# Down-projection additions two banks at a time, ahead of the fourth convolution

## The chip, the cores and the metric

The kernel runs on one core of one Trainium2 chip. The metric is the device time of one execution in microseconds (us). The core's engines run their own instruction streams and meet at semaphores: TensorE (PE, matmuls), VectorE (DVE), ScalarE (ACT), GpSimd (POOL) and SyncE (SP, which issues the loads).

## What is computed

One step of a hybrid decoder layer, for a prompt of 2048 tokens and for 8 sample tokens with cached state, all in float32. The part in question is the feed-forward network with a short causal convolution over time:

```python
xf = rmsnorm(x, P['norm_ffn'][l])
up = xf @ P['w_up'][l]
upc, ffn_new = causal_dwconv(up, ffn_prev, P['ffn_conv_w'][l])
u, gt = jnp.split(upc, 2, axis=-1)
x = x + (jax.nn.silu(gt) * u) @ P['w_down'][l]
```

D is 1024, the hidden width 2816, so `w_up` has 5632 columns and `w_down` 2816 rows. The convolution has three taps in each channel.

## The kernel before

The prompt goes through in four blocks of 512 tokens (b = 0 to 3), with features on the partitions. Every weight slab of 128x1024 is loaded by SP into one of two buffers `wraw`, split into a high part `whi` by ACT (`split_w`, L1108) and a low part `wlo` by POOL (L571), and each product is three matmuls: high by high, high by low, low by high. Activations are split likewise, the high part by ACT (`split_x`), the low part by DVE (`lo`, L1492).

The FFN of a block is a loop of 11 iterations (i = 0 to 10), each with four tiles of 128 hidden channels: a = 0 and 2 are the two `u` tiles, a = 1 and 3 their gates. The engines do, in program order:

- PE: `ffn_up(i)` (L875), four slabs of 24 matmuls into banks 0 to 3; then `ffn_down(i - 1)` (L882), two slabs (halves), each into banks 0, 1, 4, 5 (`DOWN_BANK`), six matmuls a bank. The second half uses the same four banks, so it waits until the sums of the first have been taken out of them. The loop ends with `ffn_up(10)`, `ffn_down(9)`, `ffn_down(10)`; a down product waits for `h_ready`, the low parts of the hidden tiles.
- ACT: `ffn_up` (L1241) follows each up slab, splits the next slab of that buffer and evicts the tile from its bank into `eb`; `ffn_silu` (L1295) applies silu to the two gates; then two weight splits behind the halves of the down product, and `ffn_hidden` (L1303), the high parts of the hidden tiles.
- POOL: the low part of each slab, then `carries` (L604), which puts the last two columns of the block before in front of the tile.
- DVE: `ffn_conv` (L1756), for each tile three operations (L1760 and two that are recorded at L1490); then `ffn_add` (L1803), eight additions of a bank into the residual `xT` (recorded at L1487), each of which frees its bank (L1812); then `ffn_hidden` (L1792), two products and two low parts. At the end of a block `ffn_add(True)` also sums the squares of the new residual.

In block 2 (b == SAMPLE_FFN) the sample tokens go through the FFN along with the prompt. PE then starts each up slab with small matmuls of the sample rows into bank 6 (`sample_slab`, L678) and waits for that bank ahead of the first of an iteration:

```python
if j == 0:
    e.wait_ge(free[bk], c(free[bk]))
```

DVE frees bank 6 at L1787, in the sample part at the end of `ffn_conv`, once it has copied the sums out. In blocks 0 and 1, DVE, PE and ACT do other work on the sample tokens between the iterations (`wkv_side`, `attention_side`).

Of the kernel before, what the change touches and what calls it, by code (L numbers as in the profile page):

```python
# [11 lines left out]
ACT = mybir.ActivationFunctionType  # L12
ALU = mybir.AluOpType
# [4 lines left out]
KT = D // P  # L18
# [15 lines left out]
NF = FFN // P  # L34
# [41 lines left out]
def hybrid_decoder_step(nc, I, O):  # L76
# [3 lines left out]
    with ctx:  # L80
# [10 lines left out]
        psum = ctx.enter_context(nc.psum_tensor("psum", [P, 8, 512], F32))  # L91
# [3 lines left out]
        fcw = sb("fcw", [P, 3 * 2 * NF])  # L95
# [17 lines left out]
        xT = sb("xT", [P, KT, TB])  # L113
# [34 lines left out]
        sffn = sb("sffn", [P, 2 * NF, 2 * B])  # L148
# [73 lines left out]
        free = sems("free", 8)  # L222
# [879 lines left out]
        def _(e):  # L1102
            c = Counts()

            def act(out, src, func=ACT.Copy, **k):
                return e.activation(out, src, func, **k)  # L1106
# [185 lines left out]
                    e.wait_ge(s_a2p, c(s_a2p, 2))  # L1292
                    e.sem_inc(free[6], 1)

            def ffn_silu(sample):  # L1295
                for a in (1, 3):
                    e.wait_ge(v2a, c(v2a))
                    act(fc[:, a, :], fc[:, a, :], ACT.Silu).then_inc(a2v, 1)
                if sample:
                    e.wait_ge(s_v2a, c(s_v2a))  # L1300
                    act(sw[:, 4:6, 0, :], sw[:, 2:4, 0, :], ACT.Silu).then_inc(s_a2v, 1)

            def ffn_hidden():  # L1303
                for j in range(2):
                    split_x(j, dst=hhi)

            def one_block(b, last):
# [115 lines left out]
                for k in range(KT):  # L1423
                    split_x(k)
                ffn_up(b, 0)
                ffn_silu(sample)
                ffn_hidden()
                for i in range(NF // 2 - 1):
                    ffn_up(b, i + 1)
                    ffn_silu(sample)  # L1430
                    for j in range(2):
                        e.wait_ge(slab_done[j], c(slab_done[j]))
                        split_w(j)
                        if sample:
                            c.skip(raw_used[j], 1)
                    ffn_hidden()
                exp_table()
                for k in range(KT):
# [44 lines left out]
        def _(e):  # L1483
            c = Counts()

            def tt(out, a, b, op=ALU.mult):
                return e.tensor_tensor(out, a, b, op)  # L1487
# [27 lines left out]
            def acc_add(j):  # L1515
                e.wait_ge(sq_ready, c(sq_ready))
                tt(acc, acc, stage[:, j, :], ALU.add).then_inc(vch, 1)
                e.wait_ge(vch, c(vch))
                e.sem_inc(sq_free, 1)
# [233 lines left out]
                        head_out(h - 1)  # L1753
                head_out(NXH - 1)

            def ffn_conv(i, sample):  # L1756
                for a, tile in ((0, 2 * i), (1, 2 * i + NF), (2, 2 * i + 1), (3, 2 * i + NF + 1)):
                    w = [fcw[:, bass.ds(tile + t * 2 * NF, 1)] for t in range(3)]
                    e.wait_ge(eb_carry[a], c(eb_carry[a]))
                    e.tensor_scalar(fc[:, a, :], eb[:, a, 0:TB], w[0], None, ALU.mult).then_inc(vch, 1)  # L1760
                    e.wait_ge(vch, c(vch))
                    stt(fc[:, a, :], eb[:, a, 1:TB + 1], w[1], fc[:, a, :], ALU.mult, ALU.add).then_inc(vch, 1)
                    e.wait_ge(vch, c(vch))
                    stt(fc[:, a, :], eb[:, a, 2:TB + 2], w[2], fc[:, a, :], ALU.mult, ALU.add).then_inc(vch, 1)
                    e.wait_ge(vch, c(vch))
                    e.sem_inc(eb_free[a], 1)
                    if a % 2:
                        e.sem_inc(v2a, 1)
                    c.skip(slab_done[a % 2], 1)
                if sample:  # L1770
                    new = psum[:, 6, 0:4 * 2 * B].rearrange("p (j h b) -> p h j b", j=2, h=2)[:, :, :, 0:B]
                    tiles = slice(2 * i, 2 * i + 2)
                    u = sup.rearrange("p (h m) b -> p h m b", h=2)[:, :, tiles, :]
                    st = sffn[:, :, :].rearrange("p (h m) (b r) -> p h m b r", h=2, r=2)[:, :, tiles, :, :]
                    w = [fcw[:, :].rearrange("p (t h m) -> p t h m", t=3, h=2)[:, t, :, tiles].unsqueeze(3)
                         .broadcast_to([P, 2, 2, B]) for t in range(3)]
                    o, x = (sw[:, a:a + 4, 0, :].rearrange("p (h j) b -> p h j b", h=2) for a in (0, 8))
                    tt(o, st[:, :, :, :, 0], w[0]).then_inc(vch, 1)
                    e.wait_ge(vch, c(vch))
                    tt(x, st[:, :, :, :, 1], w[1]).then_inc(vch, 1)  # L1780
                    e.wait_ge(vch, c(vch))
                    tt(o, o, x, ALU.add).then_inc(vch, 1)
                    e.wait_ge(vch, c(vch))
                    e.wait_ge(s_sel, c(s_sel))
                    e.tensor_copy(u, new).then_inc(vch, 1)
                    e.wait_ge(vch, c(vch))
                    e.sem_inc(free[6], 1)  # L1787
                    tt(x, u, w[2]).then_inc(vch, 1)
                    e.wait_ge(vch, c(vch))
                    tt(o, o, x, ALU.add).then_inc(s_v2a, 1)  # L1790

            def ffn_hidden(sample):  # L1792
                for j in range(2):
                    e.wait_ge(a2v, c(a2v))
                    tt(stage[:, j, :], fc[:, 2 * j, :], fc[:, 2 * j + 1, :]).then_inc(st_ready, 1)
                    e.wait_ge(st_ready, c(st_ready))
                for j in range(2):
                    lo(j, hi=hhi, lo_=hlo, ready=h_ready)
                if sample:
                    e.wait_ge(s_a2v, c(s_a2v))  # L1800
                    tt(sh_pad[:, :, 0:B], sw[:, 0:2, 0, :], sw[:, 4:6, 0, :]).then_inc(s_v2p, 1)

            def ffn_add(final=False):  # L1803
                for k in range(KT):
                    bk = DOWN_BANK[k]
                    if k % 4 < 3:
                        e.wait_ge(fullV[bk], c(fullV[bk]))
                    else:
                        e.wait_ge(slab_done[k // 4], c(slab_done[k // 4]))
                    tt(xT[:, k, :], xT[:, k, :], psum[:, bk, :], ALU.add).then_inc(vch, 1)  # L1810
                    e.wait_ge(vch, c(vch))
                    e.sem_inc(free[bk], 1)  # L1812
                    if final:
                        e.sem_inc(xT_new, 1)
                        if k:
                            acc_add((k - 1) % 2)
                if final:
                    acc_add((KT - 1) % 2)

            def one_block(b, last):  # L1820
                acc_start()
# [161 lines left out]
                    sample_norm("norm_ffn")  # L1983
                    sample_ready()
                for i in range(NF // 2):
                    ffn_conv(i, sample)
                    if i:
                        ffn_add()
                    ffn_hidden(sample)
                    if b == SAMPLE_IN:  # L1990
                        wkv_side(i)
                    if b == SAMPLE_MIX:
                        attention_side(i)
# [232 lines left out]
```

## Time and profile before

| | us |
|---|---|
| median of 3 runs | 4489.83 |
| lowest, highest | 4485.03, 4490.52 |
| the profiled execution | 4489.42 |
| its span, first to last instruction | 4487.5 |

The mean granted clock of PE in the profiled execution was 0.950 of full speed. Busy time is summed by engine over the span; the idle time in front of an instruction is put down to what ended it. Names such as `psum<-hhi,whi` are the tiles written and read. An entry `DVEq L1812` among the waits is a semaphore that DVE's queue raised at line 1812.

### The profile page before, as it was taken

The page shows a single profiled execution, that of the slowest core. Times are in us where ns is not written, and L with a number is a line of the kernel's source. Part 1 is how long each engine was busy: PE and PEld are TensorE (multiplying, and loading weights), DVE is VectorE, ACT ScalarE, POOL GpSimd, SP SyncE. Part 2 cuts the span into 40 slices and gives each one's busy share as a digit, 9 for nine tenths or more (in the row PEclk, how much of TensorE's full clock was granted, in tenths as well). Part 3 has the DMA queues.
Part 4 walks back from the last instruction along what each step waited for, and adds up shares of the span by engine and source line. Part 5 has one row for each costly group of instructions (what it writes and reads, how often), then busy time and mean ns, then how long its engine had stood idle before and what let it go on. Part 6 is the DMA issues. An engine that isn't in the chain of part 4 may idle for free.

```text
span 4487.5 us, 57158 instructions
## 1 busy us (share of the span) xinstructions
PE 3971.4 (88%) x21386; PEld 3202.4 (71%) x21386; DVE 2308.7 (51%) x4622; ACT 1499.2 (33%) x2943; POOL 1450.7 (32%) x1233
## 2 busy tenths in 40 slices
PE   3699988889889998888979998889997999888997
PEld 3579966767667976577757896567774799656775
DVE  1245653548536663576553665344555456445554
ACT  1243333422334333323234333332223433333332
POOL 6233122345324112244424312134441331214442
PEclk9899998999989999999989999889998999989998
DMA  2320021343232012343322102122222300312231
GB/s 64 129 76 25 1 95 47 89 125 97 94 99 62 2 62 62 118 156 108 127 85 85 29 1 89 43 80 81 84 81 80 89 16 1 104 45 81 90 93 63
DMA packets 457442, 331.66 MB, mean 74 GB/s; under 512 B 18692, under 2 KB 421006, under 8 KB 454838
## 3 DMA queue, kind: packets, MB, share of 16 engines
q1 hardware_dynamic: 457166, 328.00, 23.8%
q8 instruction: 170, 2.79, 0.3%
q14 instruction: 106, 0.87, 0.1%
HBM read 306.43 MB, written 21.73 MB: 73 GB/s over the span
## 4 chain that ended last, share of the span: by engine, by line
PE 68%; DVE 16%; issue 4%; POOL 4%; ACT 4%; DMA 2%; DVEq 0%; SPq 0%; ACTq 0%; POOLq 0%
PE psum L666 67%; POOL wlo L571 3%; DVE xlo L1487 2%; DVE zr L1490 2%; DVE xT L1487 2%; PE psum L670 2%; ACT whi L1106 1%; DVE shifted L1487 1%; DVE sev L2144 1%; DVE ws L1487 1%; DMA wraw<-in_w_up 1%; DVE stage L1487 1%; POOL stage L495 1%; DVE zr L1760 1%; DVE S L1696 1%
## 5 line engine op out<-in xcount | busy, mean ns | idle before, releaser
L571 POOL TENSOR_TENSOR wlo<-wraw,whi 128x1024 fp32r<-128x1024 f32 x480 | 1169.2, 2437 | 2477.4 <-ACT whi L1106 2476.8
L666 PE MATMUL psum<-xhi,whi 128*128 128x512 f32 (+1 forms) x3136 | 1249.4, 398 | 93.4 <-DVE xlo L1487 63.1
L666 PE MATMUL psum<-xlo,whi 128*128 128x512 f32 (+1 forms) x3136 | 1221.0, 389 | 0.0
L666 PE MATMUL psum<-xhi,wlo 128*128 128x512 f32 (+1 forms) x3136 | 1218.1, 388 | 0.0
L1106 ACT ACTIVATE whi<-wraw 128x1024 fp32r<-128x1024 f32 x480 | 507.4, 1057 | 1300.8 <-PE psum L666 1202.3
L666 PEld LDWEIGHTS psum<-xhi,whi 128*128 128x128 f32 x3136 | 595.2, 190 | 291.9 <-issue 85.3
L666 PEld LDWEIGHTS psum<-xhi,wlo 128*128 128x128 f32 x3136 | 596.6, 190 | 123.2
L666 PEld LDWEIGHTS psum<-xlo,whi 128*128 128x128 f32 x3136 | 597.6, 191 | 112.4 <-issue 1.9
L1487 DVE TENSOR_TENSOR xT<-xT,psum 128x512 f32<-128x512 f32 x416 | 285.9, 687 | 211.5 <-PE psum L666 172.0
L1760 DVE TENSOR_SCALAR zr<-zr,fcw 128x512 f32<-128x512 f32 x176 | 95.6, 543 | 570.1 <-POOL fcarry L608 565.9
L666 PE MATMUL psum<-hhi,whi 128*128 128x512 f32 x704 | 288.4, 410 | 92.9 <-DVEq L1812 75.5
L666 PE MATMUL psum<-ws 128*128 128x64 f32 (+1 forms) x2560 | 337.9, 276 | 0.0
L666 PEld LDWEIGHTS psum<-ws 128*128 128x128 f32 x2560 | 311.2, 192 | 2.3 <-issue 2.2
L666 PE MATMUL psum<-hlo,whi 128*128 128x512 f32 x704 | 281.8, 400 | 0.0
L1490 DVE SCALAR_TENSOR_TENSOR zr<-zr,fcw 128x512 f32<-128x512 f32 x352 | 274.8, 781 | 12.5
L666 PE MATMUL psum<-hhi,wlo 128*128 128x512 f32 x704 | 280.8, 399 | 0.0
L1487 DVE TENSOR_TENSOR shifted<-shifted,stage 128x512 f32<-128x512 f32 x128 | 208.6, 1630 | 98.0 <-ACT stage L1106 59.1
L1106 ACT ACTIVATE zr<-psum 128x512 f32<-128x512 f32 (+2 forms) x296 | 159.1, 538 | 281.4 <-PE psum L670 151.5
L666 PEld LDWEIGHTS psum<-hhi,whi 128*128 128x128 f32 x704 | 136.8, 194 | 143.9 <-issue 84.7
L1106 ACT ACTIVATE ws<-psum 128x64 f32<-128x64 f32 (+2 forms) x448 | 118.5, 290 | 352.9 <-PE psum L666 268.5
L666 PE MATMUL psum<-stage,xT 128*128 128x64 f32 x1152 | 186.6, 276 | 0.0
L1657 DVE COPY_PREDICATED ws<-merge_mask,psum 128x64 f32<-128x64 uint8 x576 | 111.7, 242 | 144.7 <-PE psum L666 129.9
(303 smaller groups left out, 4691.4 us busy)
## 6 DMA issues: line engine op xcount, KB each, us to landing
wraw<-in_w_up SPq DMA_DIRECT2D x176, 512.0 KB, 3.8
wraw<-in_w_in SPq DMA_DIRECT2D x104, 512.0 KB, 3.9
wraw<-in_w_down SPq DMA_DIRECT2D x88, 512.0 KB, 3.5
wraw<-in_w_out SPq DMA_DIRECT2D x32, 512.0 KB, 4.0
wraw<-in_wq SPq DMA_DIRECT2D x32, 512.0 KB, 4.1
wraw<-in_wo SPq DMA_DIRECT2D x32, 512.0 KB, 4.0
kkn_y<-in_x_prompt SPq DMA_DIRECT2D x4, 2048.0 KB, 9.3
xT_scratch<-xT SPq DMA_DIRECT2D x4, 2048.0 KB, 7.6
```

What stands on the lines that cost most here:

```text
L495: e.affine_select(out=dst, in_=src, compare_op=op, fill=fill, base=base, pattern=pattern, channel_multiplier=ch).then_inc(gch, 1)
L571: return e.tensor_tensor(wlo[i][:, :, :], wraw[i][:, :, :], whi[i][:, :, :].bitcast(F32), ALU.subtract).then_inc(lo_ready[i], 1)
L666: return e.matmul(out, lhsT, rhs, start=start, stop=stop)
L670: return e.transpose(out, src, ident[0:n, 0:n])
L1106: return e.activation(out, src, func, **k)
L1487: return e.tensor_tensor(out, a, b, op)
L1490: return e.scalar_tensor_tensor(out, a, s, b, op0, op1)
L1657: return e.copy_predicated(half(QT[i][:, p, side, :], m, 1 - side), merge_mask[:, l, side, :].rearrange("p (q w) -> p q w", w=m), data)
L1696: e.tensor_scalar(S[:, p, :], S[:, p, :], gC[i][:, p:p + 1], None, ALU.mult).then_inc(vch, 1)
L1760: e.tensor_scalar(fc[:, a, :], eb[:, a, 0:TB], w[0], None, ALU.mult).then_inc(vch, 1)
L2144: e.tensor_tensor_reduce(prod, wide[n][:, m * D + h * 256:m * D + h * 256 + 256], qrow[b % 3][:, h * 256:h * 256 + 256], 1.0, 0.0, ALU.mul ...
```

## The change

`ffn_conv` is called twice, with tiles 0 to 2 and then with tile 3, and in DVE's order `ffn_add` stands between the two calls. `ffn_add` takes two neighbouring banks in one instruction of 128x1024, so four additions replace eight; it waits for the second bank of a pair and then frees both. The sample part of `ffn_conv` goes with tile 3. On ACT, silu of tile 3 stands behind the two weight splits that follow the down product, since DVE now gets to tile 3 later. At the end of a block the sums of squares are taken two at a time.

```diff
--- before.py
+++ after.py
@@ -1292,11 +1292,10 @@
                     e.wait_ge(s_a2p, c(s_a2p, 2))
                     e.sem_inc(free[6], 1)
 
-            def ffn_silu(sample):
-                for a in (1, 3):
-                    e.wait_ge(v2a, c(v2a))
-                    act(fc[:, a, :], fc[:, a, :], ACT.Silu).then_inc(a2v, 1)
-                if sample:
+            def ffn_silu(a, sample):
+                e.wait_ge(v2a, c(v2a))
+                act(fc[:, a, :], fc[:, a, :], ACT.Silu).then_inc(a2v, 1)
+                if sample and a == 3:
                     e.wait_ge(s_v2a, c(s_v2a))
                     act(sw[:, 4:6, 0, :], sw[:, 2:4, 0, :], ACT.Silu).then_inc(s_a2v, 1)
 
@@ -1423,16 +1422,18 @@
                 for k in range(KT):
                     split_x(k)
                 ffn_up(b, 0)
-                ffn_silu(sample)
+                ffn_silu(1, sample)
+                ffn_silu(3, sample)
                 ffn_hidden()
                 for i in range(NF // 2 - 1):
                     ffn_up(b, i + 1)
-                    ffn_silu(sample)
+                    ffn_silu(1, sample)
                     for j in range(2):
                         e.wait_ge(slab_done[j], c(slab_done[j]))
                         split_w(j)
                         if sample:
                             c.skip(raw_used[j], 1)
+                    ffn_silu(3, sample)
                     ffn_hidden()
                 exp_table()
                 for k in range(KT):
@@ -1753,8 +1754,9 @@
                         head_out(h - 1)
                 head_out(NXH - 1)
 
-            def ffn_conv(i, sample):
-                for a, tile in ((0, 2 * i), (1, 2 * i + NF), (2, 2 * i + 1), (3, 2 * i + NF + 1)):
+            def ffn_conv(i, sample, tiles):
+                for a in tiles:
+                    tile = 2 * i + a // 2 + NF * (a % 2)
                     w = [fcw[:, bass.ds(tile + t * 2 * NF, 1)] for t in range(3)]
                     e.wait_ge(eb_carry[a], c(eb_carry[a]))
                     e.tensor_scalar(fc[:, a, :], eb[:, a, 0:TB], w[0], None, ALU.mult).then_inc(vch, 1)
@@ -1766,13 +1768,15 @@
                     e.sem_inc(eb_free[a], 1)
                     if a % 2:
                         e.sem_inc(v2a, 1)
-                    c.skip(slab_done[a % 2], 1)
-                if sample:
+                    if a == 0:
+                        for j in range(2):
+                            c.skip(slab_done[j], 2)
+                if sample and 3 in tiles:
                     new = psum[:, 6, 0:4 * 2 * B].rearrange("p (j h b) -> p h j b", j=2, h=2)[:, :, :, 0:B]
-                    tiles = slice(2 * i, 2 * i + 2)
-                    u = sup.rearrange("p (h m) b -> p h m b", h=2)[:, :, tiles, :]
-                    st = sffn[:, :, :].rearrange("p (h m) (b r) -> p h m b r", h=2, r=2)[:, :, tiles, :, :]
-                    w = [fcw[:, :].rearrange("p (t h m) -> p t h m", t=3, h=2)[:, t, :, tiles].unsqueeze(3)
+                    pair = slice(2 * i, 2 * i + 2)
+                    u = sup.rearrange("p (h m) b -> p h m b", h=2)[:, :, pair, :]
+                    st = sffn[:, :, :].rearrange("p (h m) (b r) -> p h m b r", h=2, r=2)[:, :, pair, :, :]
+                    w = [fcw[:, :].rearrange("p (t h m) -> p t h m", t=3, h=2)[:, t, :, pair].unsqueeze(3)
                          .broadcast_to([P, 2, 2, B]) for t in range(3)]
                     o, x = (sw[:, a:a + 4, 0, :].rearrange("p (h j) b -> p h j b", h=2) for a in (0, 8))
                     tt(o, st[:, :, :, :, 0], w[0]).then_inc(vch, 1)
@@ -1801,21 +1805,26 @@
                     tt(sh_pad[:, :, 0:B], sw[:, 0:2, 0, :], sw[:, 4:6, 0, :]).then_inc(s_v2p, 1)
 
             def ffn_add(final=False):
-                for k in range(KT):
+                for k in range(0, KT, 2):
                     bk = DOWN_BANK[k]
-                    if k % 4 < 3:
-                        e.wait_ge(fullV[bk], c(fullV[bk]))
+                    c.skip(fullV[bk], 1)
+                    if k % 4 == 0:
+                        e.wait_ge(fullV[bk + 1], c(fullV[bk + 1]))
                     else:
                         e.wait_ge(slab_done[k // 4], c(slab_done[k // 4]))
-                    tt(xT[:, k, :], xT[:, k, :], psum[:, bk, :], ALU.add).then_inc(vch, 1)
-                    e.wait_ge(vch, c(vch))
-                    e.sem_inc(free[bk], 1)
+                    tt(xT[:, k:k + 2, :], xT[:, k:k + 2, :], psum[:, bk:bk + 2, :], ALU.add).then_inc(vch, 1)
+                    e.wait_ge(vch, c(vch))
+                    for j in range(2):
+                        e.sem_inc(free[bk + j], 1)
                     if final:
-                        e.sem_inc(xT_new, 1)
+                        for j in range(2):
+                            e.sem_inc(xT_new, 1)
                         if k:
-                            acc_add((k - 1) % 2)
+                            acc_add(0)
+                            acc_add(1)
                 if final:
-                    acc_add((KT - 1) % 2)
+                    acc_add(0)
+                    acc_add(1)
 
             def one_block(b, last):
                 acc_start()
@@ -1983,9 +1992,10 @@
                     sample_norm("norm_ffn")
                     sample_ready()
                 for i in range(NF // 2):
-                    ffn_conv(i, sample)
+                    ffn_conv(i, sample, (0, 1, 2))
                     if i:
                         ffn_add()
+                    ffn_conv(i, sample, (3,))
                     ffn_hidden(sample)
                     if b == SAMPLE_IN:
                         wkv_side(i)
```

DVE in block 2, an iteration from i = 1 on, before (`zr` holds `eb` and `fc`, the tiles of the convolution; `sw`, `sp` and `sffn` are of the sample rows; L1785 copies bank 6 out, and bank 6 is freed behind it):

```order
L1760 TENSOR_SCALAR zr<-zr,fcw 128x512 [waits vch,eb_carry3]
L1490 SCALAR_TENSOR_TENSOR zr<-zr,fcw 128x512 [waits vch] x2
L1487 TENSOR_TENSOR sw<-sffn,fcw 128x4x8 [waits vch] x2
L1487 TENSOR_TENSOR sw<-sw 128x4x8 [waits vch]
L1785 COPY sp<-psum 128x2x16 [waits s_sel,vch]
L1487 TENSOR_TENSOR sw<-sp,fcw 128x4x8 [waits vch]
L1487 TENSOR_TENSOR sw<-sw 128x4x8 [waits vch]
L1487 TENSOR_TENSOR xT<-xT,psum 128x512 [waits fullV0]
L1487 TENSOR_TENSOR xT<-xT,psum 128x512 [waits vch,fullV1]
L1487 TENSOR_TENSOR xT<-xT,psum 128x512 [waits vch,fullV4]
```

Now, from the end of convolution 2 on:

```order
L1491 SCALAR_TENSOR_TENSOR zr<-zr,fcw 128x512 [waits vch] x2
L1488 TENSOR_TENSOR xT<-xT,psum 128x1024 [waits vch,fullV1]
L1488 TENSOR_TENSOR xT<-xT,psum 128x1024 [waits vch,slab_done0]
L1488 TENSOR_TENSOR xT<-xT,psum 128x1024 [waits vch,fullV1]
L1488 TENSOR_TENSOR xT<-xT,psum 128x1024 [waits vch,slab_done1]
L1762 TENSOR_SCALAR zr<-zr,fcw 128x512 [waits vch,eb_carry3]
L1491 SCALAR_TENSOR_TENSOR zr<-zr,fcw 128x512 [waits vch] x2
L1488 TENSOR_TENSOR sw<-sffn,fcw 128x4x8 [waits vch] x2
L1488 TENSOR_TENSOR sw<-sw 128x4x8 [waits vch]
L1789 COPY sp<-psum 128x2x16 [waits s_sel,vch]
```

The four wide additions, the last of which waits for the end of the down product (`slab_done1`), stand ahead of convolution 3 and of the sample operations.

PE in block 2, from the last matmuls of `ffn_down` to the first of the next `ffn_up`; these rows are the same before and now (`xs_pad` holds the sample rows, `free6` is bank 6):

```order
L666 MATMUL psum<-hlo,whi 128x512
L666 MATMUL psum<-hhi,wlo 128x512
L666 MATMUL psum<-wraw,xs_pad 32x128 [waits free6,lo_ready0]
L666 MATMUL psum<-wraw,xs_pad 32x128 x7
L666 MATMUL psum<-xhi,whi 128x512 [waits free0]
L666 MATMUL psum<-xlo,whi 128x512
```

The wait for bank 6 stands right behind the down product.

ACT in block 2, from the first silu behind the evictions (`zr<-zr` is silu of a gate, `sw<-sw` that of the sample rows), before:

```order
L1106 ACTIVATE zr<-psum 128x512 [waits eb_free3]
L1106 ACTIVATE zr<-zr 128x512 [waits ach,v2a]
L1106 ACTIVATE zr<-zr 128x512 [waits v2a]
L1106 ACTIVATE sw<-sw 128x2x8 [waits s_v2a]
L1106 ACTIVATE whi<-wraw 128x1024 [waits raw_ready0,slab_done0]
L1106 ACTIVATE whi<-wraw 128x1024 [waits raw_ready1,slab_done1]
L1106 ACTIVATE hhi<-stage 128x512 [waits st_ready] x2
L1106 ACTIVATE whi<-wraw 128x1024 [waits raw_ready0,slab_done0]
```

Now:

```order
L1106 ACTIVATE zr<-psum 128x512 [waits eb_free3]
L1106 ACTIVATE zr<-zr 128x512 [waits ach,v2a]
L1106 ACTIVATE whi<-wraw 128x1024 [waits raw_ready0,slab_done0]
L1106 ACTIVATE whi<-wraw 128x1024 [waits raw_ready1,slab_done1]
L1106 ACTIVATE zr<-zr 128x512 [waits v2a]
L1106 ACTIVATE sw<-sw 128x2x8 [waits s_v2a]
L1106 ACTIVATE hhi<-stage 128x512 [waits st_ready] x2
L1106 ACTIVATE whi<-wraw 128x1024 [waits raw_ready0,slab_done0]
```

Silu of tile 3 moved behind the two weight splits; the split for the next up slab still stands behind the hidden tiles.

## Rows read from the trace of the kernel before

**Rows 1.** The page, part 1: engine, busy us, share of the span, instructions.

```profile
PE 3971.4 (88%) x21386; PEld 3202.4 (71%) x21386; DVE 2308.7 (51%) x4622; ACT 1499.2 (33%) x2943; POOL 1450.7 (32%) x1233
```

**Rows 2.** Waits of PE, whole span: us in total, times, longest us.

```profile
PE psum L666 <- DVEq L1812: 75.5, 38, 8.6
...
PE psum L666 <- DVE hlo L1487: 23.6, 4, 6.1
...
PE psum L666 <- DVEq L1787: 6.5, 1, 6.5
```

**Rows 3.** Timeline of DVE, block 0, iteration 2: start, us, instruction, idle before.

```profile
900.47 0.48 DVE L1760 TENSOR_SCALAR zr<-zr,fcw 128x512 f32<-128x512 f32 x1 [3.38 <-POOL fcarry L608]
...
902.77 4.85 DVE L1487 TENSOR_TENSOR xT<-xT,psum 128x512 f32<-128x512 f32 x6 [0.25 <-DVE zr L1490]
...
909.42 0.69 DVE L1487 TENSOR_TENSOR xT<-xT,psum 128x512 f32<-128x512 f32 x1 [0.67 <-PE psum L666]
910.26 3.50 DVE L1487 TENSOR_TENSOR stage<-zr 128x512 f32<-128x512 f32 x2
...
914.52 0.69 DVE L1487 TENSOR_TENSOR hlo<-stage,hhi 128x512 fp32r<-128x512 f32 x1 [0.17 <-ACT hhi L1106]
...
937.44 3.19 DVE L1487 TENSOR_TENSOR xT<-xT,psum 128x512 f32<-128x512 f32 x4 [0.25 <-DVE zr L1490]
```

**Rows 4.** Timeline of PE between the two halves of that down product.

```profile
901.78 0.39 PE L666 MATMUL psum<-hhi,wlo 128*128 128x512 f32 x1
903.66 0.47 PE L666 MATMUL psum<-hhi,whi 128*128 128x512 f32 x1 [1.49 <-DVEq L1812]
```

**Rows 5.** Timeline of ACT, same iteration: the split after the hidden tiles.

```profile
914.86 1.06 ACT L1106 ACTIVATE whi<-wraw 128x1024 fp32r<-128x1024 f32 x1 [0.44 <-PE psum L666]
```

**Rows 6.** Timeline of POOL, same iteration: low parts of two slabs.

```profile
910.56 2.65 POOL L571 TENSOR_TENSOR wlo<-wraw,whi 128x1024 fp32r<-128x1024 f32 x1 [3.77 <-ACT whi L1106]
916.00 2.40 POOL L571 TENSOR_TENSOR wlo<-wraw,whi 128x1024 fp32r<-128x1024 f32 x1 [2.79 <-ACT whi L1106]
```

**Rows 7.** Groups of DVE in block 2's FFN by shape: busy us, mean ns.

```profile
L1490 DVE SCALAR_TENSOR_TENSOR zr<-zr,fcw 128x512 f32<-128x512 f32 x88 | 66.2, 752 | 3.1
L1487 DVE TENSOR_TENSOR xT<-xT,psum 128x512 f32<-128x512 f32 x88 | 60.4, 686 | 22.7 <-PE psum L666 13.9 <-DVE xT L1487 0.5
L1487 DVE TENSOR_TENSOR stage<-zr 128x512 f32<-128x512 f32 x22 | 36.2, 1688 | 1.5
```

**Rows 8.** Line 1760 in block 0's FFN: duration ns, min/median/max.

```profile
L1760 DVE TENSOR_SCALAR zr<-zr,fcw x44: 485/486/2528, 821.5 to 1199.4; 128x512 f32<-128x512 f32 x44
```

**Rows 9.** Groups of DVE by shape, whole span: a product with PSUM input.

```profile
L1487 DVE TENSOR_TENSOR ws<-psum,gram_mask 128x384 f32<-128x384 f32 x64 | 35.7, 557 | 9.1 <-DVE gb L1487 1.0 <-DVE ws L1487 0.5 <-PE psum L666 0.3
```

**Rows 10.** Timeline of DVE, block 2: sample operations behind convolution 3.

```profile
3066.05 0.42 DVE L1487 TENSOR_TENSOR sw<-sffn,fcw 128x32 f32<-128x32 f32 x2 [0.25 <-DVE zr L1490]
...
3066.72 0.19 DVE L1785 COPY sp<-psum 128x32 f32<-128x32 f32 x1
```

**Rows 11.** Timeline of PE, block 2, up(1): behind the wait for bank 6.

```profile
2992.68 1.08 PE L666 MATMUL psum<-wraw,xs_pad 128*32 128x128 f32 x16 [6.50 <-DVEq L1787]
2993.69 0.80 PE L666 MATMUL psum<-xhi,whi 128*128 128x512 f32 x1
...
2998.49 0.39 PE L666 MATMUL psum<-xhi,wlo 128*128 128x512 f32 x1
2998.72 0.40 PE L666 MATMUL psum<-xhi,whi 128*128 128x512 f32 x1
...
3001.55 0.64 PE L666 MATMUL psum<-wraw,xs_pad 128*32 128x128 f32 x16
```

**Rows 12.** Window behind that wait: us, PE busy (x), PEclk, DMA share, GB/s.

```profile
2992.70:2998.50 5.80, 5.80 (x28) 0.51 0.32 93
```

**Rows 13.** Waits of PE for L1812: in block 1's FFN, then block 3's.

```profile
PE psum L666 <- DVEq L1812: 29.6, 8, 8.6
...
PE psum L666 <- DVEq L1812: 17.4, 10, 1.7
```

## The prediction

> **What bounds the kernel now.** I read first the page's engine shares: TensorE (PE) is busy 88% of the span [rows 1], so a change pays or costs by what it does to PE's idle time. The second view is the list of what PE waited for [rows 2]. Three rows concern the code that changes. L1812 is where VectorE (DVE) frees a bank after an addition of a down tile: 75.5 us in 38 waits. `hlo` is PE waiting for the last hidden tile of a block: 23.6 us in 4 waits, one a block. L1787 is where DVE frees bank 6 after the sample rows' convolution: one wait only, 6.5 us, though PE asks for that bank in eleven iterations of block 2 (b == SAMPLE_FFN).
>
> The third view is the timeline of one ordinary iteration. DVE works through convolution 3 and starts the additions at 902.77 [rows 3]; PE has ended the first half of the down product, starts its last matmul at 901.78 and goes on only at 903.66 [rows 4], with the bank that the first addition frees. At a normal step of 0.23 us [rows 11] that is 1.65 us lost, and with a slower restart some 2.0 us of a 34.67 us iteration (the additions start at 902.77 and at 937.44 [rows 3]). In block 2 the sample matmuls fill part of it and 0.95 is lost. In block 3 (b = 3) all ten gaps are of this plain kind, in block 1 three are long because DVE comes late from the sample attention [rows 13].
>
> **What the change does, step by step.** I count from t = 0, when the second half of the down product is visible as done; DVE starts on it at 909.42 [rows 3], and ScalarE (ACT) with it.
>
> Pair addition. No row has 128x1024 with a PSUM input. 128x384 takes 557 ns [rows 9] and 128x512 686 [rows 7], so 130 ns for 128 columns: 686 + 4 x 130 = 1.21 us. Bounds: 0.69 (no dearer than one bank) to 1.37 (two). I take 1.21, the slope's value. The first pair is added as soon as its two banks are full, 2.7 us into the first half (six matmuls of 0.23 a bank), and banks 0 and 1 are free at 4.0 + 0.2; PE wants them at 5.4. So the old wait goes, with 1.3 us of margin.
>
> Convolution 3 now starts behind the last pair: 1.21 + 0.25 (the gap between the two kinds of work, at 902.77) = t 1.46. Meanwhile ACT's split of the weights hands GpSimd (POOL) a slab at 910.56, t 1.14 [rows 6], for 2.4 us. Where DVE's work on two SBUF operands falls under such a split, it stands still: the two `stage` products take 1688 ns in the mean, while additions with a PSUM operand keep 686 [rows 7]. The convolution's first operation is one of these: 486 ns, but 2528 at worst [rows 8]. In the rows of before all convolutions but a few miss the split; now all the third ones hit it. The split ends at 3.54; the first operation about 0.3 behind it, at 3.85; the two others (0.75 each [rows 7]) end at 5.4. Bounds: 3.5 (no collision) to 5.9 (the 0.55 that a `stage` product ends behind the split, 913.76 against 913.21 [rows 3, 6]).
>
> The Trainium skill ("SBUF — State Buffer", Who interferes with whom) says that a VectorE instruction with two SBUF inputs, or in a two-port mode, blocks fully against a GpSimd instruction that reads SBUF, and one with a single SBUF input does not. The trace agrees in all three kinds of row above. This is the rule that speaks against the change: it takes additions, which the split can't touch, from beside the split, and puts a convolution there; without it the sum below would be about 19 us smaller in block 2 alone (nine times 2.1).
>
> Behind convolution 3 on its queue stand, in block 2, the sample convolution, then everywhere the hidden product. Three things wait for them.
>
> (a) Bank 6, block 2. PE's program asks for bank 6 at the very start of up(i+1), right behind down(i-1). Before, DVE freed it ahead of the additions, so long ago. Now it is freed behind an addition that can't start until PE's last down matmul is done: PE must idle, in nine iterations (i = 1 to 9; at i = 0 there is no addition and the old 6.5 us stay). The chain: convolution end 5.4; from a convolution's end to the end of the copy 1.1 (3065.80 to 3066.91 [rows 10]); 0.2 until PE starts (as from the end of the first addition, 902.77 + 0.69, to 903.66 [rows 3, 4]): t 6.7. PE would have gone on at t -0.1, so 6.8 us a time. Bounds 4.9 to 7.3 (the ends of convolution 3 above).
>
> (b) The clock. Behind the one wait of that kind the granted clock was 0.51 for 5.8 us [rows 12], near the lower of its two levels (1.2 GHz of 2.4): the 12 matmuls from 2993.69 to 2998.49 took 4.80 instead of 12 x 0.23 = 2.76 [rows 11], and the 16 small ones before them 1.01 instead of the 0.64 of the next slab's: 2.4 us. A wait of nearly the same length should bring the same. Bounds: nothing, to 5 us.
>
> Sum for block 2: 9 x (6.8 + 2.4 - 0.95 for the old gap) = **+74**.
>
> (c) The last iteration of each block. PE does up(10), down(9), down(10), and down(10) needs the hidden tile of iteration 10. Before, its second part ended at 915.21, t 5.8 [rows 3]. Now: convolution 5.4, silu of tile 3 till 6.2, second product till 7.0, its high part on ACT till 7.7, low part till 8.4, against 5.8 + 0.2: 2.8 us more in three blocks, and 4.0 in block 2, where the sample operations stand in between: **+12**.
>
> (d) The weights of the third up slab. ACT now waits for silu 3 and both hidden tiles (t 7.7) before it splits the next slab, which it did at 914.86, t 5.44 [rows 5]. Split 7.6 to 8.7, POOL 8.75 to 11.15, PE at 11.35 instead of 10.65: a new wait of 0.7 us, 0.75 with its restart. Where the old gap of 2.0 goes, 1.25 is left. That holds 9 times in block 3, 6 in block 0, 3 in block 1; one gap of block 1 was shorter (0.8 left), and the last gap of each block has no next up slab and gives all it had (2.0, 2.0, 1.7, 0.95). Together 22.5 + 0.8 + 6.65 = **-30**. Two iterations of block 1 had no gap and get the new wait: +1.5. In block 2, PE itself comes late, and the wait is covered.
>
> (e) Late iterations, three in block 0 and three in block 1, where DVE comes from sample work. One convolution less ahead of the first addition saves 2.05 + 0.25, the pair costs 0.5 more; but the sample work starts 2.6 later (8.4 against 5.8): +0.9 each, **+6** with the 1.5 rounded in: +7.
>
> (f) The final additions: the running sum of squares now goes by pairs. Behind the last matmul stand one pair, four sums of 0.69 + 0.15 and a square, some 5 us, against 3 to 5 before; in blocks 0 to 2 a split falls among them either way. I take +1 in block 3, bounds 0 to 2 a block.
>
> SP's queue is not rewritten; its loads go out when POOL is done with a slab. The latest, at t 11.15, takes some 4 us and is wanted past t 16: covered. POOL's own order is the same.
>
> Sum: 74 + 12 - 30 + 7 + 1 = +64. The profiled execution took 4489.42 us, 0.4 below the median of the three runs; 4489.8 + 64 is **4554 us**, 1.4% slower.
>
> **Rivals.** 1, *faster*: convolution 3 gets ahead of the split. It starts at t 0.94 if the pair costs no more than one bank; anything under 0.89 us for the pair decides it, since then POOL, at 1.14, is the one that waits. Bank 6 is free at t 4.3, 4.4 us a time, and suppose the clock stays up: 9 x (4.4 - 0.95) = 31; the gaps pay in full, some -44; the last iterations +4, the late ones -5: -14, 4476. For it: nothing but the lack of a row of that width. Against it: the slope of [rows 7, 9], and the clock after other waits of 4 to 6 us, the `hlo` ones among them. 0.05.
>
> 2, *the clock holds*: as forecast without (b), 64 - 22 = +42, 4532. Against it the row of the one such wait [rows 12]; for it that it is only one, with a slower iteration around it. 0.12.
>
> 3, *dearer throughout*: the clock stays down for the whole of the next slab (5 us a time, +22), or the weights' wait eats the gain of the plain iterations (another -10 lost): 4574 to 4586. 0.13.
>
> 4, *the change doesn't do what it says*: the pair comes too late for PE, and the old gap stays. It would need 1.3 us more than I count; then the -30 goes: 4584. 0.02.
>
> The forecast has the rest, 0.68. The **range** takes in rivals 2 and most of 3 and leaves out 1, 4 and the far end of 3: 4525 to 4580. Under 0.2%, 9 us, a measurement of this kernel can't tell from no change. Only rival 1 is not slower by more than that, and with a low clock it comes out near no change: faster 0.03, same 0.03, slower 0.94.
>
> **What would show it.** In the list of PE's waits: the bank-6 row ten times with some 67 us instead of once with 6.5; the row of the freed down banks gone but for late iterations; `hlo` at 35; POOL's low parts some 15 times more, under 1 us each. DVE's first convolution operation with a mean well over 0.9 us. Nine further stretches at the lower clock in block 2, and that block alone longer by some 75. If block 2 is not longer, the forecast is wrong at (a); if blocks 0, 1 and 3 together are longer, at (d).

## The result, and the profile after

The changed kernel takes 4549.26 us (median of four runs, 4546.44 to 4559.64), against 4487.43 for the kernel before beside it (4482.99 to 4490.52): a ratio of 1.0143, 95% interval 1.0124 to 1.0162, so 1.4% slower. 4554 was forecast, with a range of 4525 to 4580.

Of the 61 us more of the span, 17.7 are busy time of PE, whose matmuls are as many as before [rows 1], and the rest is idle time. The page's first part:

```profile
PE 3989.1 (88%) x21386; PEld 3217.5 (71%) x21386; DVE 2324.0 (51%) x4446; ACT 1498.5 (33%) x2943; POOL 1459.5 (32%) x1233
```

What PE waited for over the whole span (us in total, times, longest):

```profile
PE psum L666 <- DVEq L1524: 83.8, 16, 8.2
PE psum L666 <- DVEq L1791: 66.7, 10, 6.7
...
PE psum L666 <- POOL wlo L571: 52.2, 46, 16.0
...
PE psum L666 <- DVE hlo L1488: 35.8, 4, 10.1
PE psum L666 <- DVEq L1818: 25.0, 5, 9.2
```

Against [rows 2]: the wait for the freed down banks (now L1818) fell from 75.5 us in 38 to 25.0 in 5, and bank 6 (now L1791), one wait of 6.5 before, is waited for ten times. The wait for the last hidden tiles is up by 12.2 us. L1524 is the sums of squares at the block's ends. Two rows of the kernel before, for comparison:

```profile
PE psum L666 <- DVEq L1523: 78.9, 16, 7.2
...
PE psum L666 <- POOL wlo L571: 33.4, 17, 13.1
```

The waits for POOL's low parts are 29 more, and 18.8 us more.

Where in the program this falls shows best from the starts of DVE's first convolution, iteration by iteration. From that of iteration 0 to that of iteration 10, so without the last iteration, the FFN of a block took (us, one profiled execution each; the last two kernels come below):

| block | before | after | sample convolution first | two single additions ahead |
|---|---|---|---|---|
| 0 | 361.6 | 360.8 | 361.7 | 347.7 |
| 1 | 362.6 | 363.2 | 364.0 | 352.3 |
| 2 | 387.6 | 463.6 | 373.7 | 379.8 |
| 3 | 334.9 | 323.8 | 323.8 | 316.8 |

Block 2 alone is longer by 76.1, block 3 is shorter by 11.1, the other two are within 1 us of what they were. Per settled iteration: 47.7 instead of 39.3 us in block 2, 33.24 instead of 34.65 in block 3.

PE's timeline in an iteration of block 2 (start, us, instruction, idle before):

```profile
3073.24 0.39 PE L666 MATMUL psum<-hhi,wlo 128*128 128x512 f32 x1
3080.31 1.08 PE L666 MATMUL psum<-wraw,xs_pad 128*32 128x128 f32 x16 [6.68 <-DVEq L1791]
3081.32 0.80 PE L666 MATMUL psum<-xhi,whi 128*128 128x512 f32 x1
```

Nine such gaps, of 6.68 or 6.69 us, stand there. The kernel before has none at this place; its gap in such an iteration, 0.79 us for the first down bank, lies between the two halves of the down product. What DVE does in that time:

```profile
3073.66 1.22 DVE L1488 TENSOR_TENSOR xT<-xT,psum 128x1024 f32<-128x1024 f32 x1 [1.50 <-PE psum L666]
3075.13 2.28 DVE L1762 TENSOR_SCALAR zr<-zr,fcw 128x512 f32<-128x512 f32 x1 [0.25 <-DVE xT L1488]
3077.45 1.54 DVE L1491 SCALAR_TENSOR_TENSOR zr<-zr,fcw 128x512 f32<-128x512 f32 x2
3079.23 0.42 DVE L1488 TENSOR_TENSOR sw<-sffn,fcw 128x32 f32<-128x32 f32 x2 [0.25 <-DVE zr L1491]
...
3079.91 0.19 DVE L1789 COPY sp<-psum 128x32 f32<-128x32 f32 x1
```

and POOL:

```profile
3074.79 2.34 POOL L571 TENSOR_TENSOR wlo<-wraw,whi 128x1024 fp32r<-128x1024 f32 x1 [3.84 <-ACT whi L1106]
```

The pair addition can only start at 3073.66, when PE's last down matmul is done; convolution 3 follows, and its first operation ends 0.28 behind POOL's split instead of taking 0.49; PE starts 0.2 behind the copy. The groups of DVE by shape, block 2, show the same in the mean (busy us, mean ns):

```profile
L1488 DVE TENSOR_TENSOR xT<-xT,psum 128x1024 f32<-128x1024 f32 x43 | 52.5, 1221 | 106.9 <-PE psum L666 106.9
L1762 DVE TENSOR_SCALAR zr<-zr,fcw 128x512 f32<-128x512 f32 x44 | 41.4, 942 | 201.8 <-POOL fcarry L608 199.1 <-DVE xT L1488 2.5
...
L1488 DVE TENSOR_TENSOR stage<-zr 128x512 f32<-128x512 f32 x22 | 14.1, 684 | 0.0
```

The collision with the split has moved from the `stage` products (1688 ns before [rows 7], 684 now) to the convolution's first operation (one in four takes 2.3 us, hence the mean of 942).

The granted clock behind two of these waits (us, busy and count of PE, PEld, DVE, ACT, POOL, PEclk, DMA share, GB/s):

```profile
3080.50:3085.40 4.90, 4.90 (x26) 3.66 (x20) 2.93 (x6) 1.45 (x3) 0.00 (x0) 0.50 0.37 107
3128.30:3133.20 4.90, 4.90 (x23) 3.66 (x15) 2.68 (x5) 1.40 (x3) 0.00 (x0) 0.50 0.36 107
```

PE is busy throughout, at the lower of its two levels.

### The profile page after: what moved, and what is told of

It reads as the page before. It is cut to its first block, busy times and chain, and to the rows that moved or that the text cites. A ratio compares the mean times of both kernels' runs of the same rounds, so it can differ in the third digit from the quotient of the medians.

```text
span 4548.5 us, 56982 instructions
## 1 busy us (share of the span) xinstructions
PE 3989.1 (88%) x21386; PEld 3217.5 (71%) x21386; DVE 2324.0 (51%) x4446; ACT 1498.5 (33%) x2943; POOL 1459.5 (32%) x1233
## 4 chain that ended last, share of the span: by engine, by line
PE 67%; DVE 19%; issue 4%; POOL 3%; ACT 3%; DMA 2%; DVEq 0%; SPq 0%; ACTq 0%; POOLq 0%
PE psum L666 66%; DVE zr L1491 2%; DVE zr L1762 2%; DVE xlo L1488 2%; POOL wlo L571 2%; DVE xT L1488 2%; PE psum L670 1%; DVE stage L1488 1%; DVE sev L2154 1%; DVE shifted L1488 1%; DVE ws L1488 1%; ACT whi L1106 1%; DMA wraw<-in_w_up 1%; POOL stage L495 1%; DVE S L1697 1%
## 5 line engine op out<-in xcount | busy, mean ns | idle before, releaser
L666 PE MATMUL psum<-xhi,whi 128*128 128x512 f32 (+1 forms) x3136 | 1262.4, 403 | 111.2 <-DVE xlo L1488 62.1
L1488 DVE TENSOR_TENSOR xT<-xT,psum 128x1024 f32<-128x1024 f32 (+1 forms) x240 | 258.9, 1079 | 424.0 <-PE psum L666 421.0
L1762 DVE TENSOR_SCALAR zr<-zr,fcw 128x512 f32<-128x512 f32 x176 | 164.0, 932 | 409.6 <-POOL fcarry L608 392.7
L1491 DVE SCALAR_TENSOR_TENSOR zr<-zr,fcw 128x512 f32<-128x512 f32 x352 | 316.7, 900 | 12.5
```

What stands on the lines that cost most here:

```text
L666: return e.matmul(out, lhsT, rhs, start=start, stop=stop)
L1491: return e.scalar_tensor_tensor(out, a, s, b, op0, op1)
```

## The experiments

Two theories. **W**, the forecast's: block 2 loses because bank 6 is released behind the last additions, so that PE must idle and then runs at the low clock. **D**, the rival: DVE's work is dearer in the new form wherever it stands (the pair additions, convolution 3 under the split). The third and fourth runs take the change's two halves apart, and the last two put together what the first four showed.

### The sample convolution ahead of the additions

The changed kernel, with the sample part of `ffn_conv` in a function of its own:

```diff
                     ffn_conv(i, sample, (0, 1, 2))
+                    sample_conv(i, sample)
                     if i:
                         ffn_add()
                     ffn_conv(i, sample, (3,))
```

> The changed kernel with one thing moved: in block 2 the sample rows' convolution, which frees bank 6, stands ahead of the additions instead of behind convolution 3. Theory W (PE pays for bank 6 being freed behind the additions, and for the low clock after each such wait): the bank-6 wait is back to one of 6.5 us, the FFN of block 2 is at least as short as before, total 4549 - 9 x (6.7 + 2.4) + some 8 = about 4475 us, a little under the kernel before, which is the -30 of the vanished gaps less the dearer ends of the blocks. Theory D (what costs is convolution 3 being late and stuck under GpSimd's split, in all blocks): no more than 10 us come back, about 4540.

Measured: 4469.2 us (4461.13 to 4472.8), ratio to before 0.996 (0.9945 to 0.9975). That is 80 us less than the changed kernel, and faster than the kernel before. Waits of PE, whole span:

```profile
PE psum L666 <- POOL wlo L571: 52.0, 43, 16.0
...
PE psum L666 <- DVE hlo L1488: 34.4, 4, 8.8
PE psum L666 <- DVEq L1819: 25.3, 4, 9.2
```

Those three rows are nearly the changed kernel's; the bank-6 row is gone but for one of 0.5 us. The wait of 6.5 in iteration 0, which W expected to stay, went too. The same stretch of block 2 in the kernel before, in the changed one, and in this one:

```profile
2990.00:3350.00 360.00, 350.19 (x2106) 267.51 (x2107) 175.77 (x288) 104.53 (x146) 140.56 (x125) 0.99 0.26 80
```

```profile
2990.00:3350.00 360.00, 313.21 (x1788) 238.99 (x1787) 135.84 (x198) 88.61 (x122) 119.43 (x108) 0.91 0.22 67
```

```profile
2990.00:3350.00 360.00, 359.49 (x2179) 275.75 (x2178) 198.84 (x260) 109.64 (x154) 144.93 (x133) 1.00 0.27 83
```

In 360 us PE is busy 350, 313 and 359 us, at a granted clock of 0.99, 0.91 and 1.00. With bank 6 released in time PE has no gap there, though the pair additions and the split's collision are still in place: an iteration takes 38.4 us, 9.3 less than the changed kernel's. 6.7 of that is the wait, so 2.6 are the clock's. W holds, D falls for block 2. The 80 us are a little less than the FFNs gave back: nine iterations make 84, iteration 0 another 7, and code that is the same in both kernels ran some 14 us longer in the profiled execution.

### The sample convolution between the additions and convolution 3

The call of `sample_conv` two lines further down, behind `ffn_add()`. The question is what the clock costs behind a shorter wait.

> The changed kernel with the sample rows' convolution between the additions and convolution 3, so that bank 6 still waits for the last addition but not for convolution 3. Theory W: wait of 1.2 + 0.25 + 1.1 + 0.3 = 2.9 us instead of 6.7, nine times. If the low clock comes only after the long waits, 4549 - 9 x (3.8 + 2.4) = 4493 us and full clock in block 2's iterations; if it comes after every wait, 4549 - 9 x 3.8 = 4515 us with nine stretches at the low clock. Theory D: about 4545, since convolution 3 is as late as in the changed kernel.

Measured: 4518.0 us (4510.98 to 4525.08), ratio 1.0072 (1.0055 to 1.0088). The bank-6 row of PE's waits:

```profile
PE psum L666 <- DVEq L1792: 40.4, 10, 4.4
```

The wait is longer than I expected, because the sample's two products of 128x32, both of whose operands are in SBUF, fall under the split in their turn. DVE's timeline, then POOL's:

```profile
3109.12 2.28 DVE L1488 TENSOR_TENSOR sw<-sffn,fcw 128x32 f32<-128x32 f32 x2 [0.25 <-DVE xT L1488]
```

```profile
3108.78 2.34 POOL L571 TENSOR_TENSOR wlo<-wraw,whi 128x1024 fp32r<-128x1024 f32 x1 [3.84 <-ACT whi L1106]
```

2.28 us for what takes 0.42 where no split is in progress (3079.23 in the changed kernel). The Trainium skill ("SBUF — State Buffer", Who interferes with whom) says that such a VectorE instruction contends with a GpSimd one that reads SBUF, that the ports they share are locked by one of them at a time, and that the order of issue, not the shape, decides which one blocks; the trace agrees, with these 1.86 us lost on products of 32 columns.

The clock, behind two of the waits:

```profile
3068.00:3071.40 3.40, 3.40 (x16) 2.57 (x9) 3.08 (x5) 1.27 (x3) 0.00 (x0) 0.51 0.50 148
3112.40:3115.80 3.40, 3.40 (x19) 2.48 (x11) 3.08 (x6) 1.18 (x3) 0.00 (x0) 0.50 0.48 144
```

So waits of 4.4 us bring a low stretch each time too, a shorter one than behind 6.7. An iteration takes 44.4 us: 6.0 more than without the wait, 4.44 of it the gap and 1.6 the clock. The second of the two expectations holds in its mechanism. That its 4515 is near is in part luck: each wait was 1.5 us longer than expected, each low stretch cost 1.0 less than behind the long waits, and the wait in iteration 0, which the expectation left as it was, shrank from 6.5 to 0.5.

### The pair additions in the old place

The kernel before, with the additions (the final ones too) in pairs:

```diff
-                for k in range(KT):
+                for k in range(0, KT, 2):
...
-                    tt(xT[:, k, :], xT[:, k, :], psum[:, bk, :], ALU.add).then_inc(vch, 1)
+                    tt(xT[:, k:k + 2, :], xT[:, k:k + 2, :], psum[:, bk:bk + 2, :], ALU.add).then_inc(vch, 1)
...
-                    e.sem_inc(free[bk], 1)
+                    for j in range(2):
+                        e.sem_inc(free[bk + j], 1)
```

> The kernel before with the additions taken two banks at a time, in their old place behind convolution 3 and the sample part. Theory W with a pair of 1.22 us: the bank that PE waits for is freed 0.53 us later, in some 35 iterations, +18, and the sums of squares by pairs at the end of the blocks +4: about 4509 us; the freed-bank wait grows from 75.5 to some 94. Rival (fewer instructions on VectorE help by themselves): 4487 or less.

Measured: 4534.72 us (4531.3 to 4536.88), ratio 1.0109 (1.0092 to 1.0126), 26 us beyond the dearer of the two expectations. Waits of PE for the freed banks, and one of them in block 3:

```profile
PE psum L666 <- DVEq L1814: 98.0, 39, 9.8
```

```profile
4139.52 0.47 PE L666 MATMUL psum<-hhi,whi 128*128 128x512 f32 x1 [2.28 <-DVEq L1814]
```

In the kernel before, the same wait:

```profile
4144.69 0.47 PE L666 MATMUL psum<-hhi,whi 128*128 128x512 f32 x1 [1.75 <-DVEq L1812]
```

The first bank comes free 0.53 us later, as W has it: 22.5 us more in this row. The sums of squares add 4.9 (83.8 against 78.9) and the hidden tiles 1.9. The other 18 or so of the 47 us are about what the clock costs: its mean is 0.946 over 4531 us against 0.950 over 4487.5, an estimated 20 us if PE is taken as busy throughout. Three windows behind such gaps in this run, and one in the kernel before:

```profile
4140.00:4143.30 3.30, 3.30 (x9) 2.56 (x9) 0.77 (x1) 0.00 (x0) 2.06 (x1) 0.50 0.01 3
4176.30:4179.70 3.40, 3.39 (x10) 2.69 (x11) 1.22 (x1) 0.10 (x1) 2.38 (x1) 0.67 0.00 0
4213.20:4216.60 3.40, 3.40 (x15) 2.82 (x16) 1.64 (x2) 0.02 (x1) 2.40 (x1) 1.00 0.00 0
```

```profile
4144.70:4148.10 3.40, 3.40 (x15) 2.81 (x16) 2.81 (x5) 0.62 (x1) 2.40 (x1) 1.00 0.00 0
```

The gaps of 1.75 leave the clock up. Of those of 2.28, six of the ten in block 3 are followed by a low stretch, the others not; iterations take about 36.8 us with one and 35.2 without, against 34.6 in the kernel before. So a gap longer by half a microsecond costs up to 2.2 us. Neither theory had this.

### The new order with additions of one bank

The changed kernel with `ffn_add` as it was (eight additions, final ones too). This tries rival 1's mechanism: additions that end earlier let convolution 3 get ahead of the split.

> The changed kernel with the additions bank by bank, as before, in their new place. The last addition then ends at t 0.69, convolution 3 begins at t 0.94, ahead of GpSimd's split at 1.14. If being ahead frees it from the split (the prediction's rival 1): bank-6 wait 4.4 us, about 4549 - 9 x 2.3 - 4 = 4524 us, and convolution operations of full speed there. If the split gets in behind the first operation and the second one is stuck instead: convolution 3 ends at about t 5.1, bank-6 wait 6.4, about 4549 - 9 x 0.3 - 4 = 4542 us, with the long time on the second or third operation instead of the first.

Measured: 4534.25 us (4530.39 to 4540.01), ratio 1.0109 (1.0094 to 1.0124). The bank-6 row of PE's waits, DVE's timeline in block 2, and POOL's:

```profile
PE psum L666 <- DVEq L1791: 62.9, 10, 6.7
```

```profile
3123.89 0.48 DVE L1762 TENSOR_SCALAR zr<-zr,fcw 128x512 f32<-128x512 f32 x1
3124.41 3.50 DVE L1491 SCALAR_TENSOR_TENSOR zr<-zr,fcw 128x512 f32<-128x512 f32 x2
```

```profile
3124.19 2.39 POOL L571 TENSOR_TENSOR wlo<-wraw,whi 128x1024 fp32r<-128x1024 f32 x1 [3.83 <-ACT whi L1106]
```

In eight of the nine iterations the convolution's first operation does get ahead, at full speed; the split gets in behind it, and the second operation stands (3.50 for two that take 1.54). The mean wait is 6.3 instead of 6.7. The time lies between the two that were expected, 4524 and 4542; the mechanism is the second's. Three dependent operations don't hold the split off: rival 1 would have failed even with a pair at the price of one bank. With the run before, it also shows that order and pairs each cost about 47 us by themselves and 62 together: they don't add. The order takes away the gaps that the pairs lengthen (25.0 us in 5 waits in the changed kernel, 98.0 in 39 with pairs alone), which would explain it.

### One pair ahead of convolution 3

If the first two banks are what PE needs early, and hidden tiles and bank 6 what it needs next, then only the first pair belongs ahead of convolution 3:

```diff
                     ffn_conv(i, sample, (0, 1, 2))
                     if i:
-                        ffn_add()
+                        ffn_pair(0)
                     ffn_conv(i, sample, (3,))
+                    if i:
+                        ffn_pair(2)
+                    sample_conv(i, sample)
+                    if i:
+                        ffn_pair(4)
+                        ffn_pair(6)
                     ffn_hidden(sample)
```

On ACT, silu of tile 3 stands behind the first of the two splits instead of the second. The final additions are single.

> VectorE does three convolutions, one pair addition (down tiles 0 and 1), the fourth convolution, one pair addition (tiles 2 and 3), the sample convolution, the two pairs of the second half, the hidden tiles; the final additions are single as before. ScalarE: silu, split of the first half, silu (with the sample's), split of the second. Theory W (what costs is the place of bank 6's release behind the whole row of additions, and the late hidden tiles; what the order saves is the first bank's wait): the first two banks come free one convolution (about 1.8 us) earlier than before and all bank waits of the additions go, the hidden tiles come as early as before, bank 6 comes free before TensorE reaches it. Of before's waits on single additions (75.5 us in 38) nearly all goes: 4487 - 50 to 62 = 4425 to 4437, and the fourth down tile's release leaves bank 4 barely in time. Theory D (the pair additions themselves, or the split that gets in behind the first instruction of the fourth convolution, cost time wherever they stand): no better than 4469, the time of the run with the sample convolution alone moved ahead, since waits of 1 to 3 us for the second pair appear in each of some 40 iterations.

Measured: 4439.04 us (4434.11 to 4443.46), ratio to before (4485.36 in these runs) 0.9896 (0.9882 to 0.9911). It is 1% faster than before, 2 us above the upper end of W's range. Waits of PE:

```profile
PE psum L666 <- POOL wlo L571: 40.5, 21, 16.5
PE psum L666 <- DVE hlo L1489: 25.5, 4, 6.6
PE psum L666 <- DVEq L1819: 22.4, 7, 7.5
```

No waits for the second pair appear in blocks 2 and 3, and the time is 30 us below D's, so D falls here too. The split no longer meets convolution 3 there, whose first operation takes 0.49 us again, so this run says nothing of what that collision costs. Iterations take 38.4 us in block 2 and 32.65 in block 3.

### The same with additions of one bank

`ffn_pair(k)` does two additions of one bank each.

> The order of the run with one pair ahead, with additions of one bank each. Bank 0 comes free 0.6 us sooner, bank 1 as late or 0.1 us later. Theory W: the time is set by the order, so within 10 us of the run with pairs (4425 to 4440), to either side. Theory D (two banks at a time bring or cost something by themselves): more than 10 us apart; slower than the pairs if the additions' number of instructions counts (16 more waits between dependent instructions per iteration of 0.06 us would give about 0.3 us in an iteration of block 3, some 15 us over 43), faster if the first bank's later release counts (0.6 us in 38 iterations, 23 us).

Measured: 4424.68 us (4418.15 to 4432.83), ratio 0.986 (0.9843 to 0.9876): 1.4% faster than before, the fastest of all, and 14 us faster than with pairs, more than W allowed, so here D holds: two banks at a time cost by themselves, in the direction of the first bank's later release. The order gives most of the gain; the pairs take some of it back. Its waits:

```profile
PE psum L666 <- POOL wlo L571: 39.1, 21, 15.1
...
PE psum L666 <- DVE hlo L1489: 24.0, 4, 6.6
...
PE psum L666 <- DVEq L1818: 18.6, 6, 6.3
```

In the settled iterations the two kernels are alike (38.43 and 32.65 us). Block 2 takes 6.1 us more than with the sample convolution first, because here the old wait for bank 6 in iteration 0 is still there (33.9 us to the next iteration instead of 27.1). The FFN of blocks 0 and 1 takes 347.7 and 352.3 with singles, 352.6 and 355.1 with pairs: 7.7 us, of which 3.8 is the freed-bank row, in the late iterations, where the first addition frees its bank 0.5 sooner. The rest of the 14 I can't place; the profiled executions themselves are 10.6 apart.

## Why the prediction was right

The total was right within 5 us, and so were the two large terms, (a) and (b), by their own mechanism; the total's closeness is in part luck (below). By its steps:

- **Pair addition**: 1.22 us against 1.21 by the slope of [rows 7, 9].
- **Convolution 3 under the split**: 2.28 to 2.35 us for its first operation in nearly all iterations, against 2.39; the run with single additions showed that the split gets in anyway. One reading was wrong: this operation has one tensor operand in SBUF and a column of scalars, not two SBUF operands. That it stands under the split is what the rows show; why it does, no run here separates.
- **(a) and (b)**: the waits are 6.69 us (6.8 forecast), the clock 2.6 behind each (2.4). Block 2 grew by 76.1 against +74. The run with the sample convolution first removed both and kept the pairs, the order and the split's collision; it also shortened iteration 0 by 7 us and block 2's wait for the hidden tiles by 1.35 (10.15 to 8.8).
- **(c)**: `hlo` rose by 12.2 us, against 12. The runs with the new order keep it (34.4 with the sample convolution first, 34.4 with single additions), those with pairs alone and with a pair ahead don't (25.5 each): it is the late convolution 3, with the silu behind it.
- **(d)**: in block 3 an iteration gained 1.4 us, against 1.25: the old gap was 1.74 us (2.0 forecast with its restart), and the new wait for POOL's low part, there nine times, is 0.3 us (0.75). PE's waits between 4170 and 4500 us:

```profile
PE psum L666 <- DVE hlo L1488: 8.6, 1, 8.6
PE psum L666 <- POOL wlo L571: 2.8, 9, 0.3
```

- **Where (d) failed**: I counted the same 0.7 us wait six times in block 0. In three iterations it is 2.3, as long as the gap that went, or longer. PE's waits between 1000 and 1120 us:

```profile
PE psum L666 <- POOL wlo L571: 6.8, 3, 2.3
```

DVE's and POOL's timelines in one of these iterations:

```profile
1060.27 2.29 DVE L1488 TENSOR_TENSOR ws<-sw,ws 128x2048 f32<-128x2048 f32 x1
```

```profile
1060.42 4.34 POOL L571 TENSOR_TENSOR wlo<-wraw,whi 128x1024 fp32r<-128x1024 f32 x1 [5.17 <-ACT whi L1106]
```

The same two in the kernel before:

```profile
1069.15 2.29 DVE L1487 TENSOR_TENSOR ws<-sw,ws 128x2048 f32<-128x2048 f32 x1
```

```profile
1069.90 3.79 POOL L571 TENSOR_TENSOR wlo<-wraw,whi 128x1024 fp32r<-128x1024 f32 x1 [2.79 <-ACT whi L1106]
```

DVE's sample work on two SBUF operands starts 0.15 us ahead of the split and holds it for two microseconds: 4.34 instead of 2.39. This collision isn't new. In these three iterations the split took 3.79 to 3.82 us before the change too, but PE didn't wait for it; (d) reckoned with 2.4 everywhere, though the trace of the kernel before had the longer ones. The three waits are 4.8 us more than counted (2.3 instead of 0.7 each). How much of them is in block 0's 0.8, where (d) and (e) together had about 5, can't be read off, since two other things moved there: iteration 0, which the change leaves alone, ran 1.7 us shorter at a granted clock of 1.00 instead of 0.93, and the one long wait for a low part went from 13.1 to 16.0 us. Only the trace shows this; no run took that sample work away.

- **(f)**: PE's waits for the sums of squares rose to 83.8 us in 16, from 78.9 before: +4.9, not +1, within the bound of 2 a block. The run with pairs alone has 83.8 and the one with single additions 79.2, so it is the paired final additions.

Some of the sums were off by a little: in (c), 8.4 against 5.8 + 0.2 is 2.4, not 2.8 (2.7 was measured); in (e), 0.5 + 2.6 - 2.3 is 0.8, not 0.9; the collision costs 5.4 - 3.5 = 1.9 us a time by the chain, not 2.1 (1.8 was measured); the halves of rival 3 alone give 4576 and 4564, not 4574. Together they move the forecast by some 2 us.

The rivals: 1 fell by its mechanism; 2 fell, since the low clock follows each of the nine waits; 3 fell in both its halves, the clock costing 2.6 and not 5, and the weights' wait in the plain iterations 0.3; 4 fell, with the old wait there 5 times instead of 38.

From DVE's first convolution to PE's last matmul of the down product, the last iteration included, the four FFNs changed by -2.5, -0.1, +80.4 and -12.8 us: 65.0 together, against 63 for (a) to (e). (f) adds 4.9. The total still rose by less (61.0 between the profiled executions, 61.8 between the medians, 64 forecast), because code that didn't change ran some 9 us shorter in this execution: the first FFN, for one, begins at 816.5 us instead of 821.5, and over all the runs it begins between 816.0 and 822.5. Terms of a few us are read from their rows; the total can't confirm them.

## What to carry to other kernels

Before work is moved ahead on a queue, list every semaphore that the displaced work raises, and where the waiting engine stands when it asks: here the wait removed was 1.7 us an iteration (0.8 in block 2) and the release displaced cost 9.3 in each of nine. If several buffers come free at one point, put ahead only what the waiting engine needs first; one addition per bank, two ahead, beat both kernels. And fewer, larger instructions release later: an instruction that frees two banks frees the first when the second is done.

## What the runs showed of the hardware

A low stretch of PE's clock doesn't need a long wait: in block 3 gaps of 1.75 us left the granted clock at 1.00, and six of ten gaps of 2.28 us were followed by 0.50. Two DVE products of 128x32 on two SBUF operands that came 0.34 us behind POOL's split took 2.28 us instead of 0.42 and ended 0.28 us behind it. And the blocking goes both ways: POOL's split took 4.34 and 3.79 us instead of 2.39 where a DVE product of 2.29 us had started 0.15 and 0.75 us earlier.
